# Top-16 search and decode of two heads at a time inside the query projection; a gather ring of twelve places

## The chip, the cores and the metric

One NeuronCore of a Trainium2 chip runs the whole step. The time is the device time of one execution in microseconds. Engines: TensorE (PE, weight loads PEld), VectorE (DVE), ScalarE (ACT), GpSimd (POOL) and SyncE (SP). POOL issues the row gathers, SP the blocks of weights, ACT the small loads and the stores.

## The reference

An inference step of a trunk of two layers over 128 context tokens (group "prompt") and 256 latent tokens (group "sample"), 1,024 channels, all in float32. Each layer does this, for either group:

```
h = rmsnorm(x) * (1 + sc1) + sh1;  u = h @ w_in              # 2,584 columns
y = [SSD scan | gated delta net | 2-D Fourier mix | windowed attention](u)
x = x + g1 * (y @ w_out);  h2 = rmsnorm(x) * (1 + sc2) + sh2
x = x + g2 * peer(h2)
```

`peer` picks experts by product keys. The query h2 @ w_q has 8 heads of two halves. Each half is scored against 128 keys and keeps its best 16; of the 16 x 16 sums of a head the best 16 remain, which gives 128 expert numbers and softmax gates for each token. Then out = sum over e of gate_e * gelu(h2 . U[e]) * V[e]. U and V have 16,384 rows of 1,024 float32 (4 KB) in each layer, and every token takes its own 128 rows of either.

## The kernel before

The tokens are three tiles of 128: t = 0 is the prompt, t = 1 and 2 are the sample. The work is four **units** `u` (`UNITS`): prompt layer 0, sample layer 0, prompt layer 1, sample layer 1. A unit's *mix* is all up to the expert numbers: `load`, `norm1`, `proj`, `intra`, `scan`, `fnet`, `attp`, `att`, `out`, `query`, `topk`. Its *expert part* comes later: for each tile a u phase (dots with U rows) and, after the GELU, a v phase (sum of V rows). Six tile passes q = 0 to 5 (1, 2, 1, 2 in the units) make twelve phases of 128 gathers.

**The gathers.** `item_rows` (L511 to L523) issues one indirect DMA for each of the 128 slots: one row for each partition, 128 rows of 4 KB. It fills place j of `ring` (8 places, `STEP`) and waits ahead of each for the place's last use (`rows_used[j]`, L518). u phase (`item_u`, L1863): DVE multiplies and sums each place with the tile's h2, which it has copied to PSUM `pv` (L1875, L1882). v phase (`item_v` on PE, L988): four places (a **piece**) are multiplied into `pv` with gate columns that ACT writes (`fill_wcol`); all four have to land before the second pass frees any. `item_end` (DVE, L1890) copies `pv` to `accv`, PE transposes it and DVE adds it to `xT`.

**The order.** Each engine's program is written out by hand. `schedule` puts the expert part of unit u - 1 (a *side list*: a u or v piece is four places) between the steps of unit u's mix; `SAMPLE_WEAVE` and `PROMPT_WEAVE` say how many pieces stand behind each step, `gap` runs them. An engine executes its own share of the pieces in that order: PE the v pieces, DVE the u pieces. Unit 0 carries the blocks of the modulation weights in that way, unit 1 one tile's expert part (64 pieces), unit 2 two tiles' (128), unit 3 one tile's (64). Unit 3's own two tiles are left for the end (**the tail**): u, u, v, v, with nothing beside them.

**Query and topk.** `st_query` on PE (L945): the normalised tokens are transposed back to rows (`h2`), then sixteen projections `j` of 128 columns and, after every fourth, `scores(k)` of two heads. DVE (L1776) does `top16` on each `scores(k)`: MAX8, FIND_INDEX8, MATCH_REPLACE8 over eight (sample) or four (prompt) rows of 128, twice. `st_topk(u, i)` on DVE (L1789) then works tile by tile on all eight heads: it builds the 72 candidate sums (L1799), takes their best 16 (`top16` again), decodes the position into two key numbers by comparing, multiplying and reducing (L1832 to L1840), writes `idxu` (L1846, which releases the tile's first gather), and finishes the gates. PE transposes the numbers for the v phase (L1024).

**SBUF.** Weight blocks of 1 MB stand in `wring` (two) and, ahead of the first gather, in the places of `ring` as well (`BORROWED` = 4). The space for the descriptors of POOL's DMAs is the default of 16,384 bytes of each partition.

## Time and profile before

| | |
|---|---|
| three runs | 3165.59, 3181.35, 3193.66 us; median 3181.35 |
| the profiled execution | 3171.95 us, its span 3170.1 us, mean granted clock 0.802 |
| busy: PE, DVE, POOL, ACT | 1905.3, 1708.2, 1459.5, 371.4 us |
| DMA | 959.28 MB, mean 303 GB/s; gathers 805.40 MB |
| first gather of q = 0, of q = 1, of q = 3, of q = 4 | 344.19, 963.12, 1775.6, 2400.68 us |
| last gather | 3149.26 us |

The page of a profile has the busy time of each engine, forty slices of the span, the DMA queues, the chain of waits that ended last, and groups of instructions with the idle time ahead of them. "Idle <- X" names what released the engine; "remote" is a release that the profile assigns to no instruction, "issue" one with none within the last microsecond. A gather is one DMA_INDIRECT instruction on POOL.

### The profile page before, as it was taken

The numbers are of one execution on the slowest core, as the hardware profiler recorded it, in microseconds if no ns is written. First come the engines' busy times: TensorE is split into PE (matmuls) and PEld (weight loads), VectorE is DVE, ScalarE is ACT, GpSimd is POOL, SyncE is SP. The second block draws the span as 40 slices with busy tenths as digits, with TensorE's granted clock in tenths as the row PEclk, the third lists the DMA queues.
The fourth block names the chain that finished last, engine by engine and source line by source line (L and its number), as shares of the span: only waits on it lengthen the run. The fifth ranks groups of instructions, "written<-read, shape, count | busy, mean of one in ns | idle before, by whom it ended". The sixth has DMA issues, their size and how long they took to land.

```text
span 3170.1 us, 27879 instructions
## 1 busy us (share of the span) xinstructions
PE 1905.3 (60%) x10194; PEld 1118.9 (35%) x10194; DVE 1708.2 (54%) x4042; ACT 371.4 (12%) x811; POOL 1459.5 (46%) x1540
## 2 busy tenths in 40 slices
PE   5978576677883231088787676677891000077787
PEld 3857465543652220043143365552660000011111
DVE  1613799842079989841105499852159888800000
ACT  2322221111111000010110121111110000000000
POOL 0000354335234666656654554335234666666665
PEclk8969697789996665599999797788995555599999
DMA  6558697558676999989999897558665999999898
GB/s 261 200 191 318 237 380 261 180 199 298 221 273 243 414 409 406 375 292 348 338 385 366 298 372 262 186 171 297 236 234 222 381 366 376 372 356 366 332 365 318
DMA packets 249064, 959.28 MB, mean 303 GB/s; under 512 B 32352, under 2 KB 33504, under 8 KB 231136
## 3 DMA queue, kind: packets, MB, share of 16 engines
q0 software_dynamic: 221184, 805.40, 68.3%
q1 hardware_dynamic: 19584, 142.62, 12.1%
q10 hardware_dynamic: 8160, 9.47, 0.8%
q8 instruction: 82, 1.34, 0.2%
q14 instruction: 54, 0.44, 0.0%
HBM read 955.02 MB, written 2.36 MB: 302 GB/s over the span
## 4 chain that ended last, share of the span: by engine, by line
PE 30%; DVE 21%; issue 20%; DMA 13%; POOL 8%; another core or an unknown queue 5%; ACT 2%; ACTq 1%; POOLq 0%; DVEq 0%
PE pb L545 20%; DMA sb_ring<-in_peer_v,sb_idxT 10%; PE pv L545 8%; POOL sb_ring L522 8%; DVE sb_ring L1882 8%; DMA sb_ring<-in_peer_u,sb_idxu 2%; PE pb L548 2%; DVE sb_big L1424 1%; DVE sb_big L1836 1%; DVE sb_big L1832 1%; DVE sb_big L1553 1%; DVE sb_big L1840 1%; DVE sb_pos L1766 1%; DMA sb_dec<-in_x_prompt 1%
## 5 line engine op out<-in xcount | busy, mean ns | idle before, releaser
L522 POOL DMA_INDIRECT sb_ring<-in_peer_u,sb_idxu x768 | 730.9, 952 | 963.7 <-PE pv L545 379.0
L522 POOL DMA_INDIRECT sb_ring<-in_peer_v,sb_idxT x768 | 728.4, 948 | 726.7 <-PE pv L545 459.1
L1882 DVE CUSTOM_DVE_ANT_0 sb_ring<-sb_ring,pv 128x1024 f32<-128x1024 f32 x768 | 907.3, 1218 | 64.7 <-DMA sb_ring<-in_peer_u,sb_idxu 34.5
L545 PE MATMUL pv<-sb_ring,sb_wcol 128*32 128x512 f32 x3072 | 746.7, 648 | 172.2 <-DMA sb_ring<-in_peer_v,sb_idxT 135.7
L545 PE MATMUL pb<-sb_hT,sb_wring 128*128 128x256 f32 (+1 forms) x1888 | 371.5, 359 | 72.7 <-issue 36.1
L545 PEld LDWEIGHTS pv<-sb_ring,sb_wcol 128*32 128x32 f32 x3072 | 136.4, 115 | 728.1 <-DMA sb_ring<-in_peer_v,sb_idxT 507.6
L545 PEld LDWEIGHTS pb<-sb_hT,sb_wring 128*128 128x128 f32 x1888 | 325.9, 207 | 121.9 <-issue 71.0
L545 PE MATMUL pb<-sb_big 128*128 128x128 f32 (+2 forms) x1888 | 254.5, 305 | 64.7 <-DVE sb_big L1553 44.2
L548 PE MATMUL pb<-sb_cst,sb_dots 128*128 128x128 f32 x6 | 2.9, 476 | 459.7 <-issue 356.6
L545 PEld LDWEIGHTS pb<-sb_big 128*128 128x128 f32 (+1 forms) x1888 | 245.8, 215 | 81.7 <-DVE sb_big L1553 48.2
L1895 DVE COPY sb_accv<-pv 128x1024 f32<-128x1024 f32 x6 | 7.3, 1222 | 431.1 <-PE pv L545 243.8
L548 PEld LDWEIGHTS pb<-sb_cst,sb_dots 128*128 128x128 f32 x6 | 1.1, 182 | 461.9 <-issue 357.0
L545 PE MATMUL pb<-sb_big,sb_cst 128*128 128x256 f32 (+2 forms) x272 | 100.6, 530 | 84.0 <-issue 32.2
L1038 ACT ACTIVATE sb_big<-pb 128x512 f32<-128x512 f32 (+3 forms) x184 | 85.1, 467 | 550.4 <-PE pb L545 382.5
L1761 DVE MAX8 sb_xe<-sb_dec 128x8 f32<-128x128 f32 x128 | 27.9, 281 | 207.5 <-ACT sb_cv L1038 106.1
L545 PE MATMUL pb<-sb_wring,sb_hT 128*128 128x256 f32 x336 | 86.7, 411 | 39.9 <-ACT sb_big L1038 22.1
L548 PE MATMUL pb<-sb_cst,sb_big 128*128 128x128 f32 x128 | 28.6, 354 | 119.8 <-DVE sb_big L1844 94.6
L545 PEld LDWEIGHTS pb<-sb_big,sb_cst 128*128 128x128 f32 x272 | 58.4, 249 | 117.9 <-issue 52.8
L1754 DVE SCALAR_TENSOR_TENSOR sb_xT<-pb,sb_modT,sb_xT 128x128 f32<-128x128 f32 (+1 forms) x32 | 13.4, 417 | 148.2 <-PE pb L545 107.4
L545 PEld LDWEIGHTS pb<-sb_wring,sb_hT 128*128 128x128 f32 x336 | 68.7, 207 | 55.4 <-issue 45.2
L1570 DVE TENSOR_TENSOR sb_big<-sb_big,pb 128x512 f32<-128x512 f32 x60 | 41.1, 685 | 69.4 <-PE pb L545 46.2
L1038 ACT ACT_TABLE_LOAD x54 | 69.3, 1283 | 4.2 <-DVE sb_epsc L1385 3.3
(226 smaller groups left out, 1704.2 us busy)
## 6 DMA issues: line engine op xcount, KB each, us to landing
sb_wring<-in_w_in_blocks SPq DMA_DIRECT2D x32, 1024.0 KB
sb_ring<-in_w_mod_blocks SPq DMA_DIRECT2D x30, 1024.0 KB, 5.1
sb_wring<-in_w_q_blocks SPq DMA_DIRECT2D x27, 1024.0 KB
sb_wring<-in_w_mod_blocks SPq DMA_DIRECT2D x18, 1024.0 KB
sb_wring<-in_w_out_blocks SPq DMA_DIRECT2D x13, 1024.0 KB
sb_ring<-in_peer_u,sb_idxu POOLq DMA_INDIRECT x768
sb_ring<-in_peer_v,sb_idxT POOLq DMA_INDIRECT x768
sb_ring<-in_w_in_blocks SPq DMA_DIRECT2D x8, 1024.0 KB, 5.8
```

Of the source, the lines that this page charges most:

```text
L522: pool.indirect_dma_start(ring[:, j, :], None, a["tab_" + kind][l_of(q)], bass.IndirectOffsetOnAxis(ap=of, axis=0)).then_inc(rows_in[j], 16)
L545: return nc.tensor.matmul(out, lhsT, rhs, start=start, stop=stop)
L548: return nc.tensor.transpose(out, in_, ident[0:in_.shape[0], 0:in_.shape[0]])
L1038: return nc.scalar.activation(out, in_, f, **kw)
L1424: last = stt(y, cin[:, k % 2, n:n + NC], convT[:, k, n:n + 1], y, ALU.mult, ALU.add)
L1553: return tt(dst, big_at(512 * d, 4, P), bc1(lvl[:, d, lv, :], 4), ALU.mult)
L1570: tt(x, x, pb[:, 2 + d, :], ALU.add).then_inc(*tick("x_ready", (u, i, d, lv)))
L1766: last = dve.max_index(idx(r)[:, lo:lo + 8], vals(r)[:, lo:lo + 8], rows(r))
L1832: last = tt(eq[:, :, z, 0:n], bc2(at[:, :, z], n), bc1(bc1(mark[:, 0:n], 8), 8), pick)
L1836: last = tt(eq[:, :, z, 0:n], eq[:, :, z, 0:n], of[:, :, 0:n].unsqueeze(2).to_broadcast((P, 8, 8, n)), ALU.mult)
L1840: last = dve.tensor_reduce(out[:, :, z], eq[:, :, z, 0:n], AX_X, ALU.add)
L1882: dve.tensor_tensor_reduce(out=ring[:, j, :], in0=ring[:, j, :], in1=pv[:, :, :].rearrange("p a b -> p (a b)"), scale=1.0, scalar=0.0, op0 ...
```

## The change

1. `ring` has 12 places (`RING`); a row r of the whole run stands in place r % 12, and all waits on rows go by `landed(r)` and `used(r)`. Until the first gather six places' worth of weight blocks, not four, stand in it.
2. To make room: `h2` has two tiles and not three (prompt and first sample tile share one), `accv` is half as wide (`item_end` copies and transposes in two turns), `modrow` and `cpad` lie in `cinS`, the topk buffers lie in `tok`, `pos` is half, and the descriptors' space is 8,192 bytes.
3. `quarter(u, k)` on DVE does candidates, best 16 and decode for the two heads of `scores(k)`, for all tiles of the unit, right behind their `top16` and inside the query projection. `st_topk` keeps the copy to `idxu`, the gates and the transposed numbers.
4. PE and ACT do `scores(k)` after projection 4k + 4, not after 4k + 5, and the transposes to `h2` after the last `scores`.
5. Weave: in a sample unit seven v pieces move from `scan`, `fnet`, `attp`, `att` to the query and topk, where there are 20 (13 before); in the prompt unit two move from `query` to `topk0`, ahead of the transposed numbers.

```
+RING = 12
...
-    "scan": ([1, 0, 1, 0, 1, 0, 1, 0], 2), "fnet": ([], 2), "attp": ([1], 2), "att0": ([0, 1, 1], 1), "att1": ([1, 1, 1], 1),
-    "query": ([3] + [0, 0, 0, 1] * 4, 0), "topk0": ([1, 0, 1, 0, 1, 0, 1, 0, 0, 0], 0), "topk1": ([1, 0, 1, 0, 0, 0, 0, 0, 0, 0], 0)}
+    "scan": ([0, 0, 1, 0, 1, 0, 1, 0], 1), "fnet": ([], 1), "attp": ([1], 1), "att0": ([0, 1, 1], 0), "att1": ([0, 1, 1], 0),
+    "query": ([3] + [0, 1, 1, 1] * 4, 1), "topk0": ([3], 0), "topk1": ([1], 0)}
...
-    "query": ([2] + [0, 1, 0, 1, 1, 1, 1, 1] + [0, 1] * 3, 1), "topk0": ([0, 1, 0, 1, 0, 1], 7)}
+    "query": ([2] + [0, 1] * 8, 0), "topk0": ([12], 0)}
...
-        cpad = sb("cpad", [P, DC, 32])
-        modrow = sb("modrow", [P, WB])
...
-        h2 = sb("h2", [P, 3, D])
-        ring = sb("ring", [P, STEP, D])
+        h2 = sb("h2", [P, 2, D])
+        ring = sb("ring", [P, RING, D])
...
-        accv = sb("accv", [P, D])
+        accv = sb("accv", [P, D // 2])
...
+        modrow = cinS[:, 0, 2:2 + WB]
+        cpad = cinS[:, 1, 2:2 + WB].rearrange("p (a b) -> p a b", b=32)
...
+        posf = topk[:, 544:672].rearrange("p (a b) -> p a b", b=64)
+        rise = topk[:, 672:736].rearrange("p (a b) -> p a b", b=16)
         c15 = sb("c15", [P, 1], U32)
+        idxrow = topk[:, 864:1120].rearrange("p (a b) -> p a b", b=SLOTS)
         pb = ctx.enter_context(nc.psum_tensor("pb", [P, 6, 512], F32))
...
+        def landed(r):
+
+            return rows_in[r % RING], 16 * (r // RING + 1)
+
+        def used(r):
+
+            return rows_used[r % RING], r // RING + 1
+
+        def h2_of(t):
+
+            return h2[:, max(t - 1, 0), :]
...
-                    j = s % STEP
-                    if n + s // STEP:
-                        pool.wait_ge(rows_used[j], n + s // STEP)
+                    j = (n + s) % RING
+                    if n + s >= RING:
+                        pool.wait_ge(*used(n + s - RING))
...
                 pe.wait_ge(*done("h_ready", (u, 1)))
-                for i in range(nt):
-                    for k in range(2):
-                        take([2 * i + k], ("h2_copied", (u, i, k)))
-                        for c in range(4):
-                            last = tr(pb[:, 2 * i + k, c * P:c * P + P], hT[:, 4 * k + c, i * P:i * P + P])
-                        last.then_inc(*tick("h2_full", (u, i, k)))
...
                         last.then_inc(*tick("q_full", (u, j)))
+                        if half == 0 and k and k % 2 == 0:
+                            scores(u, k // 2 - 1)
                         gap(u, "query", 1 + j)
                     release_block(b, "q_full", (u, j))
-                    if k and k % 2 == 0:
-                        scores(u, k // 2 - 1)
                 scores(u, 3)
+                for i in range(nt):
+                    for k in range(2):
+                        take([2 * i + k], ("h2_copied", (u, i, k)))
+                        for c in range(4):
+                            last = tr(pb[:, 2 * i + k, c * P:c * P + P], hT[:, 4 * k + c, i * P:i * P + P])
+                        last.then_inc(*tick("h2_full", (u, i, k)))
...
 
             def st_topk(u, i):
                 q = seq_tiles(u)[i][0]
-                for k in range(10):
-                    gap(u, f"topk{i}", k)
-                pe.wait_ge(*done("idx_rows", q))
+                gap(u, f"topk{i}", 0)
+                pe.wait_ge(*done("idx_rows", u))
                 take([4], ("idxT_copied", q))
-                tr(pb[:, 4, 0:P], posf[:, 0, :]).then_inc(*tick("idxT_full", q))
+                tr(pb[:, 4, 0:P], idxrow[:, i, :]).then_inc(*tick("idxT_full", q))
...
                 for j in range(16):
                     act.wait_ge(*done("q_full", (u, j)))
                     fn(big_at(0, 16, NC)[:, j, :], pb[:, 4 + j % 2, 0:NC]).then_inc(*tick("q_copied", (u, j)))
+                    if j and j % 4 == 0:
+                        scores(j // 4 - 1)
                     gap(u, "query", 1 + j)
-                    if j >= 5 and j % 4 == 1:
-                        scores(j // 4 - 1)
                 scores(3)
+                for i in range(nt):
+                    rows_back(i)
...
                     gap(u, "query", 4 * k + 4)
                     for i in range(nt):
                         dve.wait_ge(*done("s_copied", (u, i, k)))
-                    top16(lambda r: scr[r // 4][:, 4 * k + r % 4, :], 4 * nt, lambda r: v16[:, r // 4, 4 * k + r % 4, :],
-                          lambda r: i16u[:, r, :], lambda: None)
-                    dve.tensor_copy(i16f[:, 0:nt, 4 * k:4 * k + 4, :], i16u[:, 0:4 * nt, :].rearrange("p (i r) k -> p i r k", r=4)) \
-                        .then_inc(*step())
+                    top16(lambda r: scr[r // 4][:, 4 * k + r % 4, :], 4 * nt, lambda r: v16[:, k, r, :], lambda r: i16u[:, r, :])
+                    dve.tensor_copy(i16f[:, k, 0:4 * nt, :], i16u[:, 0:4 * nt, :]).then_inc(*step())
                     dve.wait_ge(*stepped())
-
-            def st_topk(u, i):
-                g, l, nt, NC, c0 = dims(u)
-                t = GROUP_TILES[g][i]
-                points = iter(range(10))
-                cand = attnT[:, 0, :, :].rearrange("p a b -> p (a b)")[:, 0:8 * NCELLS].rearrange("p (h c) -> p h c", h=8)
-                v = v16[:, i, :, :].rearrange("p (h t) k -> p h t k", t=2)
+                    quarter(u, k)
+
+            def quarter(u, k):
+
+                nt = dims(u)[2]
+                nh = 2 * nt
+                v = v16[:, k, 0:2 * nh, :].rearrange("p (h t) e -> p h t e", t=2)
+                num = i16f[:, k, 0:2 * nh, :].rearrange("p (h t) e -> p h t e", t=2)
                 for a0, a1, width, at in CELLS:
                     rows = a1 - a0
-                    last = tt(cand[:, :, at:at + rows * width].rearrange("p h (a b) -> p h a b", b=width),
+                    last = tt(cand[:, 0:nh, at:at + rows * width].rearrange("p h (a b) -> p h a b", b=width),
                               bc2(v[:, :, 0, a0:a1], width),
-                              v[:, :, 1, 0:width].unsqueeze(2).to_broadcast((P, 8, rows, width)), ALU.add)
+                              v[:, :, 1, 0:width].unsqueeze(2).to_broadcast((P, nh, rows, width)), ALU.add)
+                dve.tensor_copy(rise[:, 0:nh, 0:1], num[:, :, 0, 0:1])
+                last = tt(rise[:, 0:nh, 1:16], num[:, :, 0, 1:16], num[:, :, 0, 0:15], ALU.subtract)
                 last.then_inc(*step())
                 dve.wait_ge(*stepped())
-                top16(lambda r: cand[:, r, :], 8, lambda r: best[:, r, :], lambda r: pos[:, 1, 16 * r:16 * r + 16],
-                      lambda: gap(u, f"topk{i}", next(points)))
-
-                ts(pos[:, 0, :], pos[:, 1, :], float(CELLS[1][3]), None, ALU.is_ge).then_inc(*step())
+                top16(lambda r: cand[:, r, :], nh, lambda r: best[:, k, r, :], lambda r: pos[:, 1, 16 * r:16 * r + 16])
+
+                n = 16 * nh
+                ts(pos[:, 0, 0:n], pos[:, 1, 0:n], float(CELLS[1][3]), None, ALU.is_ge).then_inc(*step())
                 dve.wait_ge(*stepped())
...
                 for s in range(2):
-                    gap(u, f"topk{i}", next(points))
-                    eq = big_at(0, P, 16).rearrange("p (h s) k -> p h s k", h=8)
-                    at = posf[:, s, :].rearrange("p (h s) -> p h s", h=8)
-                    out = hexp[:, s, :].rearrange("p (h s) -> p h s", h=8)
-                    mark, of, pick = ((con("cell_rows"), rise[:, :, :], ALU.is_ge), (con("iota16"), num[:, :, 1, :], ALU.is_equal))[s]
+                    eq = big_at(4096, 4, 16, 16)[:, 0:nh]
+                    at = posf[:, s, 0:n].rearrange("p (h s) -> p h s", s=16)
+                    out = hexp[:, s, 0:n].rearrange("p (h s) -> p h s", s=16)
...
-                    for z, n in halves:
-                        last = tt(eq[:, :, z, 0:n], bc2(at[:, :, z], n), bc1(bc1(mark[:, 0:n], 8), 8), pick)
+                    for z, m in halves:
+                        last = tt(eq[:, :, z, 0:m], bc2(at[:, :, z], m), bc1(bc1(mark[:, 0:m], 8), nh), pick)
...
+                two = hexp[:, :, 0:n].rearrange("p s (i h) -> p s i h", i=nt)
+                last = stt(idxrow[:, 0:nt, 32 * k:32 * k + 32], two[:, 0], float(NKEYS), two[:, 1], ALU.mult, ALU.add)
+                last.then_inc(*(tick("idx_rows", u) if k == 3 else step()))
+
+            def st_topk(u, i):
+                g, l, nt, NC, c0 = dims(u)
+                t = GROUP_TILES[g][i]
                 q = seq_tiles(u)[i][0]
-                stt(posf[:, 0, :], hexp[:, 0, :], float(NKEYS), hexp[:, 1, :], ALU.mult, ALU.add).then_inc(*tick("idx_rows", q))
-                dve.wait_ge(*done("idx_rows", q))
-                dve.tensor_copy(idxu[:, t, :], posf[:, 0, :]).then_inc(*tick("idx_ready", q))
+                if i == 0:
+                    dve.wait_ge(*done("idx_rows", u))
+                dve.tensor_copy(idxu[:, t, :], idxrow[:, i, :]).then_inc(*tick("idx_ready", q))
                 gt = gatew[:, t, :].rearrange("p (h s) -> p h s", h=8)
-                tt(gt, best[:, :, :], best[:, :, 0:1].to_broadcast((P, 8, 16)), ALU.subtract) \
+                own = best[:, :, 2 * i:2 * i + 2, :]
+                tt(gt.rearrange("p (k h) s -> p k h s", k=4), own, own[:, :, :, 0:1].to_broadcast((P, 4, 2, 16)), ALU.subtract) \
                     .then_inc(*tick("best_shifted", (u, i)))
-                gap(u, f"topk{i}", 9)
+                gap(u, f"topk{i}", 0)
                 dve.wait_ge(*done("idxT_full", q))
                 dve.tensor_copy(idxT[:, t, :], pb[:, 4, 0:P]).then_inc(*tick("idxT_copied", q))
                 dve.wait_ge(*done("gate_exp", (u, i)))
...
-                dve.wait_ge(rows_used[STEP - 1], rows_before(phase_of["v", q]) + STEPS)
-                if q:
-                    dve.wait_ge(*done("acc_full", (q - 1, 1)))
-                dve.tensor_copy(accv[:, :].rearrange("p (a b) -> p a b", a=2), pv[:, :, :]).then_inc(*tick("v_summed", q))
+                dve.wait_ge(*used(rows_before(phase_of["v", q]) + SLOTS - 1))
+                for k in range(2):
+                    if q or k:
+                        dve.wait_ge(*done("acc_full", (q, 0) if k else (q - 1, 1)))
+                    dve.tensor_copy(accv[:, :], pv[:, k, :]).then_inc(*tick("v_summed", (q, k)))
...
-        nc = _bacc.Bacc("TRN2", target_bir_lowering=False, num_devices=1)
+        nc = _bacc.Bacc("TRN2", target_bir_lowering=False, num_devices=1, dynamic_dma_scratch_size=8192)
```

## Rows read from the trace of the kernel before

**Rows 1.** Busy times by stage: us, engines (instructions), PEclk, DMA share, GB/s

```profile
963.00:1344.00 381.00, 75.66 (x330) 63.11 (x322) 347.92 (x668) 26.16 (x56) 243.00 (x256) 0.58 0.97 381
1344.00:1775.00 431.00, 345.94 (x1873) 145.47 (x1874) 111.22 (x364) 43.78 (x116) 243.53 (x256) 0.95 0.92 342
1775.00:2400.00 625.00, 462.03 (x2391) 322.09 (x2393) 386.33 (x977) 101.51 (x203) 245.06 (x256) 0.85 0.70 252
2400.00:2776.00 376.00, 4.08 (x25) 1.99 (x17) 333.89 (x599) 1.90 (x3) 241.46 (x256) 0.51 0.94 355
2776.00:3150.00 374.00, 291.43 (x1008) 51.84 (x1008) 7.88 (x19) 7.03 (x35) 240.59 (x257) 0.96 0.96 357
```

**Rows 2.** The page's DMA queues: packets, MB, share of 16 engines' span

```profile
q0 software_dynamic: 221184, 805.40, 68.3%
```

**Rows 3.** Timeline of POOL: start, duration, idle before

```profile
2457.61 0.94 POOL L522 DMA_INDIRECT sb_ring<-in_peer_u,sb_idxu  x1 [0.30 <-issue]
2428.99 0.94 POOL L522 DMA_INDIRECT sb_ring<-in_peer_u,sb_idxu  x1 [17.65 <-DVE sb_dots L1882]
```

**Rows 4.** Timeline of DVE and POOL in a stretch with waits

```profile
2657.34 1.22 DVE L1882 CUSTOM_DVE_ANT_0 sb_ring<-sb_ring,pv 128x1024 f32<-128x1024 f32 x1
2662.80 1.22 DVE L1882 CUSTOM_DVE_ANT_0 sb_ring<-sb_ring,pv 128x1024 f32<-128x1024 f32 x1 [0.48 <-issue]
...
2663.06 0.94 POOL L522 DMA_INDIRECT sb_ring<-in_peer_u,sb_idxu  x1 [1.86 <-remote]
```

**Rows 5.** POOL's waits: stretches 963:1344, 1344:1776, 2400:2776, 2776:3170 (us, times, longest)

```profile
POOL sb_ring L522 <- DVE sb_dots L1882: 49.6, 36, 17.7
...
POOL sb_ring L522 <- PE pv L545: 116.6, 42, 10.0
...
POOL sb_ring L522 <- remote: 58.7, 90, 1.9
...
POOL sb_ring L522 <- PE pv L545: 44.3, 38, 9.1
```

**Rows 6.** Busy times of short stretches, columns as in Rows 1

```profile
1030.00:1060.00 30.00, 12.44 (x62) 11.71 (x63) 27.47 (x52) 4.39 (x10) 19.57 (x22) 0.67 1.02 420
...
2445.00:2470.00 25.00, 0.00 (x0) 0.00 (x0) 24.72 (x41) 0.00 (x0) 18.78 (x20) 0.50 1.03 420
2500.00:2530.00 30.00, 0.00 (x0) 0.00 (x0) 25.99 (x43) 0.00 (x0) 20.68 (x22) 0.50 0.98 373
```

**Rows 7.** DMA of the stretch 963:1775

```profile
DMA packets 78396, 292.38 MB, mean 360 GB/s; under 512 B 9840, under 2 KB 10096, under 8 KB 75420
```

**Rows 8.** Timeline of DVE in unit 3's query and topk

```profile
2311.58 0.87 DVE L1761 MAX8 sb_xe<-sb_dec 128x8 f32<-128x128 f32 x4 [38.55 <-ACT sb_cv L1038]
...
2346.91 0.87 DVE L1761 MAX8 sb_xe<-sb_dec 128x8 f32<-128x128 f32 x4 [7.17 <-ACT sb_cv L1038]
...
2356.93 0.47 DVE L1787 CAST sb_ke<-sb_i16u 128x128 f32<-128x128 uint32 x1
...
2396.10 0.23 DVE L1846 CAST sb_idxu<-sb_big 128x128 uint32<-128x128 f32 x1
...
2420.16 0.23 DVE L1846 CAST sb_idxu<-sb_big 128x128 uint32<-128x128 f32 x1
```

**Rows 9.** Timeline of PE in unit 3's query

```profile
2337.19 7.17 PE L545 MATMUL pb<-sb_hT,sb_wring 128*128 128x256 f32 x32
2344.20 1.95 PE L545 MATMUL pb<-sb_keysT,sb_big 128*128 128x128 f32 x16
...
2352.99 1.92 PE L545 MATMUL pv<-sb_ring,sb_wcol 128*32 128x512 f32 x16
```

**Rows 10.** PE's waits: stretches 628:838 and 2061:2264

```profile
PE pv L545 <- DMA sb_ring<-in_peer_v,sb_idxT: 13.6, 19, 2.7
...
PE pv L545 <- DMA sb_ring<-in_peer_v,sb_idxT: 12.0, 17, 1.9
```

**Rows 11.** Timeline of POOL: the first gather of all

```profile
344.19 1.08 POOL L522 DMA_INDIRECT sb_ring<-in_peer_u,sb_idxu  x1 [343.74 <-PE pv L545]
```

136 lines of the change are left out of this document (66 added, 70 removed).

## The prediction

> **What bounds it now.** I read the windows by stage first, then the queues, then the gaps of POOL, then the timelines around them. By stage [rows 1] the run falls into stretches of two kinds. From 963 to 1775 and from 2400 to 3150 the DMA engines are busy 92 to 97% of the time at 342 to 381 GB/s, while no compute engine is full. These are the two stretches with 512 gathers each. Between them, 1775 to 2400, DMA is at 70% and the mix sets the pace. The first 344 us have no gather at all [rows 11]. So two quite different gains are possible: a denser gather stream, and a shorter mix.
>
> The gathers are 805.40 MB [rows 2]; divided by twelve phases of 128 that is 524,288 bytes each. When POOL waits for nothing it issues one every 0.94 + 0.30 = 1.245 us [rows 3], which is 421 GB/s, and the DMA engines keep up: 420 GB/s in 2445 to 2470, and in 1030 to 1060, where weights flow too [rows 6]. Yet 2500 to 2530 moves 373 GB/s. There POOL waits for its place. In [rows 4] its gather at 2663.06 starts 0.26 us after DVE has begun a dot at 2662.80, although the place it fills was used by the dot that started at 2657.34, four dots earlier, and ended at 2658.56. The release of a place thus reaches POOL some 4.5 us late, so that of eight places about four are really in flight. Four gathers per some 5.6 us is 1.40 us each, and 524,288 bytes in 1.40 us is 374 GB/s, the rate of that window. The releases called "remote" add up to 58.7 us in the tail's u phases [rows 5]. In v phases all four places of a piece come free at once, and POOL's waits for PE take their place: 44.3 us in the tail, 116.6 in 1344 to 1776 with its 42 waits, where PE is inside the query and projections [rows 5]. At a head of a u phase POOL stands 17.7 us [rows 3, 5]: DVE is finishing topk and the u pieces start late.
>
> **The parts, each in us against the profiled execution's own 3171.95** (9 under the median of the runs, 0.3%).
>
> (a) Unit 0, −8. Its topk stands after the last weights' work and ends with the expert numbers near 344 [rows 11]. Done in quarters, three of four heads' pairs are ready before the last projection. In a prompt quarter (one tile) the work is some 12 us by half of what a sample quarter costs below, and the last of it is what stays. Bounds 0 (PE's modulation blocks, which release the first gather, are as late as before) to −20.
>
> (b) Seven v pieces leave scan, fnet and attention in units 1 and 3 and stand where PE waits for DVE. A piece is 16 matmuls with 1.92 us [rows 9], so 7 × 1.92 × 2 = −27. What would eat it: PE is then fuller in the query. A projection pair is 3.5 us by half of the 7.17 for 32 [rows 9]; a quarter holds four projections' worth, one set of scores 1.95 and three pieces, 4 × 3.5 + 1.95 + 3 × 1.92 = 21.7. DVE in a quarter does top16 with its copy, 2346.91 to 2357.40, 10.5, and a quarter of both tiles' decode. One tile's eight heads took 24.06 (2396.10 to 2420.16 [rows 8]), so two tiles' two heads are 12.0; together 22.5. The two are even, and the query does not lengthen by more than some 4. Behind it the old topk went tile by tile for about 48 us of DVE; afterwards only one last quarter is left. The old scores of the last heads ended at 2346 [rows 9], and the numbers stood at 2396 and 2420. New, by my estimate: the last scores come at about the same time less what (b) saves, the last quarter takes 22.5 and the gates follow.
>
> (c) PE waits for v rows ahead of the query 13.6 and 12.0 us [rows 10]. With twelve places the rows are further ahead, and fewer pieces stand there. I take −14; bounds 0 and −26.
>
> (d) First gather of the next unit earlier, as its numbers no longer wait for a second tile's decode on DVE: −4 in each of units 1 and 3, −8; bounds 0 to −12. DVE also starts its u pieces near 2406 rather than 2427, which belongs to (f).
>
> (e) Unit 2, 963 to 1775, 812 us for 512 gathers and 292.38 MB [rows 7]. Lower bound: all of that at 420 GB/s is 696, −116. Upper bound: only the head stall of 17.7 goes, −18. Twelve places put eight, not four, really in flight during u phases, which removes the "remote" waits and most of the short waits for DVE. In v phases four more places cover 4 × 1.245 = 5 us of each wait for PE; with 42 waits of 2.8 us on average and 10.0 at the longest [rows 5], half of the 116.6 survives because PE's order stays. I take a bit over half of the way, −63.
>
> (f) Tail, 750 us for 512 gathers, 1.465 each. Nothing stands beside it. Bounds: at 1.245 each 637, −112; with the head stall alone −17. Waits for a place go almost wholly; phase changes and the first rows of each phase remain, so I take 1.30 each, 666, with some 4 us lost where numbers of the next tile are awaited: −80.
>
> (g) item_end in two turns: PE has to wait for DVE's copy of either half. Six of them, under 1 us each, most beside gathers: +5, bounds 0 and +10. Halved descriptor space: at zero in the sum, covered by POOL being at 0.94 of 1.245 us; if the cover is gone this is rival D. Six borrowed places instead of four for weights in unit 0: zero, as the first gather is released by PE's work and not by a block [rows 11]; bounds 0 and −5. Transposes to h2 after the query: their DVE or ACT copies now lie ahead of the first dot, some 4 × 0.5 us (0.47 for 128x128 in [rows 8] is the nearest row, so up to 2 each), hidden while the first rows are in flight for some 5.6 us; uncovered, they cost 2 to 8 at two heads. The prompt unit's two pieces ahead of its transposed numbers delay those by 2 × 1.92, and they are wanted only a u phase later.
>
> Sum: −8 −27 −14 −8 −63 −80 +5 = −195, so 2977, and against the median 2986. I say **2980**.
>
> **Rivals.**
>
> A. The 373 GB/s is what the chip gives to gathers that stand alone, and 1.40 us is its pace, not POOL's waits. For it: the share of DMA is 0.98 in that window. Against it: 420 in 2445 to 2470, also gathers alone, and the pattern of starts in [rows 4]. Then the tail gets only from 1.465 to 1.40, −32, unit 2 −45, and the sum is −8 −27 −14 −8 −45 −32 +5 = −129: 3043. Chance 0.16.
>
> F. The mean of the long stretches, 355 to 360 GB/s [rows 1, 7], is a ceiling, and the 420 of 25 or 30 us is paid back later. For it: the stretches with and without weights have nearly the same mean. Against it: 2500 to 2530 and the u phases of the tail show POOL waiting on places and not on a full queue. Then (e) and (f) are zero and the sum is −57 + 5 = −52: 3120. Chance 0.03. The Trainium skill ("DMA: Bandwidth & Descriptors", section "Where 436 GB/s comes from") has such a rule: between HBM and SBUF a limit of about 358 GB/s for a core binds. The windows at 420 [rows 6] go against it here.
>
> B. The query becomes the hold-up: DVE's quarters of 22.5 against PE's 21.7 leave every projection pair behind DVE, and units 1 and 3 give back what (b), (c) and (d) save. Then −8 −63 −80 +5 = −146: 3026. Chance 0.06.
>
> C. The ring brings the head stalls only, as v phases are held by PE and u phases by the rate of DVE's releases, whatever the depth: (e) −18 and (f) −17, with the mix gains 57 and +5: −87, 3085. Chance 0.05.
>
> E. The waits change places (numbers earlier, but PE's pieces later, the gathers stop as often as before), −30 to +30, 3142 to 3202. Chance 0.06.
>
> D. Slower. Half the space for descriptors lets POOL hold fewer gathers at once. A gather is 221,184 / 1,536 = 144 packets [rows 2]. If the smaller space holds three gathers, at a time in flight of some 5.5 us (four in 5.6, above), the pace is 1.83 us: the tail becomes 512 × 1.83 = 937, +187, unit 2 +125, and units 1 and 3 (128 × 2 gathers each in over 600 us) stay. With the rest −52: +260, 3432. It decides below four in flight; the place is POOL's issue, which would then last longer than 0.94 us. Chance 0.07.
>
> Beside D: the Trainium skill ("DMA: Bandwidth & Descriptors", section "The descriptor swizzle") spreads a transfer over sixteen engines, and the trace agrees with its 144 = 16 × 9 packets a gather. "SBUF — State Buffer" puts the reserve for descriptors at 16 KiB in each partition; what the half of it holds, no row of this trace shows.
>
> **Chances.** Forecast 0.57, A 0.16, F 0.03, B 0.06, C 0.05, E 0.06, D 0.07. About 1% is what a measurement of this kernel can tell from no change. Faster: 0.57 + 0.16 + 0.03 + 0.06 + 0.05 = 0.87; same 0.06; slower 0.07. For the forecast alone the bounds of (e) and (f) give 2890 to 3065, taken half-way as both ends together are unlikely: 2915 to 3040. To hold 8 in 10 the range must take in A and B, and all but C's outer side: 2915 to 3090.
>
> **What the profile after would show.** (a) First gather near 336, not 344. (b), (d) the first gather of q = 1 and of q = 3 after 963 − 30 and, counted from the start of its unit, some 25 sooner; DVE's quarter near 22 us, without idle time of PE in front of a scores. (c) PE's waits for v rows before the query under 5 us in either stretch. (e) u phases of unit 2 without releases called "remote", and its stretch about 750 us. (f) GB/s in the tail's u phases of 410 or more and no window near 373; the tail about 670. Head stall at the first u piece: gone, as DVE begins its dots within 8 us of the first landing. (D) POOL's DMA_INDIRECT at more than 0.94 us, with idle time for "issue".
>
> It is wrong if windows of full gathering stay at 373 with twelve places (A), if DVE's quarters hold PE (B), or if POOL's time for one gather grows (D).

## The result and the profile after

The changed kernel takes 3078.33 us (median of 10 runs, 3061.34 to 3084.89) against 3183.67 before (10 runs): ratio 0.9669, 95% interval 0.9644 to 0.9693, so 105 us or 3.3% faster. Its profiled execution is 3075.55 us with a span of 3073.8, 96 under the 3171.95 before. The forecast was 2980, so about half of the expected gain came, inside the range of 2915 to 3090.

The first gathers of the tiles divide either execution into the same stretches. All times are in us, from POOL's timeline:

| stretch | before | after | forecast of the step | measured |
|---|---|---|---|---|
| unit 0, up to the first gather | 344.2 | 359.6 | −8 | +15 |
| unit 1, to the first gather of q = 1 | 618.9 | 599.4 | with unit 3: −49 | −20 |
| unit 2, to the first of q = 3 | 812.5 | 766.5 | −63 | −46 |
| unit 3, to the first of q = 4 | 625.1 | 595.9 | | −29 |
| tail, to the end of the last gather | 749.5 | 732.8 | −80 | −17 |
| behind it | 20 | 20 | +5 | 0 |

The same table of a repeated execution of the changed kernel (the last experiment) has 358.4, 598.2, 769.4, 597.5 and 734.3. Experiments 4, 5, 6 and 9 below change nothing ahead of the tail; with them unit 1 takes 591.1 to 604.1 us, unit 2 758.6 to 774.4 and unit 3 596.0 to 600.5. So a difference of less than some 10 us in a stretch says little by itself, and in unit 0 one of 5 neither, as is seen below.

The windows of the profile after, by stage, with the columns of [rows 1]; the fourth and the fifth are the tail's u and v phases:

```profile
959.00:1320.00 361.00, 74.01 (x334) 62.34 (x334) 320.70 (x593) 26.52 (x57) 239.57 (x256) 0.57 1.01 401
1320.00:1725.00 405.00, 316.61 (x1863) 150.60 (x1863) 125.92 (x446) 43.89 (x116) 243.15 (x257) 0.91 0.95 364
1725.00:2321.00 596.00, 437.08 (x2396) 322.33 (x2396) 411.74 (x1103) 100.25 (x202) 246.73 (x257) 0.84 0.72 265
2321.00:2678.00 357.00, 5.45 (x26) 1.96 (x26) 302.79 (x523) 2.21 (x4) 239.50 (x256) 0.50 0.98 371
2678.00:3054.00 376.00, 282.30 (x1019) 50.87 (x1020) 12.43 (x26) 7.03 (x35) 239.93 (x257) 0.95 0.95 359
```

The u phases of unit 2 now move 401 GB/s (381 before), but the tail's u phases 371 and its v phases 359: the rate of before [rows 1, 6], with half as many places more. POOL's waits in 2321 to 2678 and then in 2678 to 3060, in us in total, times, longest, answer to the last lines of [rows 5]:

```profile
POOL sb_ring L540 <- remote: 57.0, 85, 1.9
...
POOL sb_ring L540 <- DVE sb_gatew L1870: 19.6, 1, 19.6
...
POOL sb_ring L540 <- remote: 49.8, 24, 3.5
POOL sb_ring L540 <- PE pv L563: 13.7, 2, 9.7
```

The releases called "remote" were 58.7 us in the u phases and are 57.0; in the v phases the name has changed from PE to "remote", and the sum has not fallen (63.5 us against 44.8). What has gone is the head stall of 17.65 [rows 3]. DVE starts its first dot ten microseconds behind the first gather, so POOL never stands there (POOL's row has its start, duration and the idle time before it; the 19.56 is its wait for the numbers):

```profile
2321.39 0.94 POOL L540 DMA_INDIRECT sb_ring<-in_peer_u,sb_idxu  x1 [19.56 <-DVE sb_gatew L1870]
...
2331.31 1.22 DVE L1906 CUSTOM_DVE_ANT_0 sb_ring<-sb_ring,pv 128x1024 f32<-128x1024 f32 x1
```

That stall is all that the tail gained: its first u phase takes 177.2 us and took 193.4, while the three others are within 3 us of before. And the pattern of [rows 4] is there unchanged, in the middle of the tail's second u phase:

```profile
2598.91 1.22 DVE L1906 CUSTOM_DVE_ANT_0 sb_ring<-sb_ring,pv 128x1024 f32<-128x1024 f32 x1 [0.20 <-issue]
2599.17 0.94 POOL L540 DMA_INDIRECT sb_ring<-in_peer_u,sb_idxu  x1 [0.49 <-remote]
2600.06 0.08 DVE L1906 DVE_READ_ACCUMULATOR2_ANT sb_dots<- 128x1 f32 x1
2600.31 1.22 DVE L1906 CUSTOM_DVE_ANT_0 sb_ring<-sb_ring,pv 128x1024 f32<-128x1024 f32 x1 [0.17 <-issue]
2600.57 0.94 POOL L540 DMA_INDIRECT sb_ring<-in_peer_u,sb_idxu  x1 [0.46 <-remote]
```

A dot starts, 0.26 us later a gather, 1.40 us later the next pair. Counted from the head of the phase the dot is now the one eight places back and not four, although the gather needs the place of the twelfth. The dots of the two places that these gathers fill had ended at 2593.68 and 2595.88, 5.5 and 4.7 us before the gathers started:

```profile
2593.60 0.08 DVE L1906 DVE_READ_ACCUMULATOR2_ANT sb_dots<- 128x1 f32 x1
...
2595.80 0.08 DVE L1906 DVE_READ_ACCUMULATOR2_ANT sb_dots<- 128x1 f32 x1
```

Four more places have only moved the pair four further apart.

One thing did change. These are DVE's waits in most of the tail's second u phase, before (2615 to 2775) and after (2516 to 2677):

```profile
DVE sb_ring L1882 <- DMA sb_ring<-in_peer_u,sb_idxu: 10.2, 21, 1.0
DVE sb_ring L1882 <- issue: 6.4, 19, 0.9
```

```profile
DVE sb_ring L1906 <- issue: 18.3, 47, 1.3
```

With eight places 21 dots waited for their row to land (23 in run 1 below, which has eight places and the new order). With twelve none does: the rows are there. Yet DVE stands idle 47 times, for a reason that the profile does not name, and the pace is the same.

### The profile page after: what moved, and what is told of

The parts are those of the page before. It is cut to its first block, busy times and chain, and to the rows that moved or that the text cites. A ratio compares the mean times of both kernels' runs of the same rounds, so it can differ in the third digit from the quotient of the medians.

```text
span 3073.8 us, 28125 instructions
## 1 busy us (share of the span) xinstructions
PE 1828.1 (59%) x10194; PEld 1130.3 (37%) x10194; DVE 1728.4 (56%) x4297; ACT 369.5 (12%) x811; POOL 1454.9 (47%) x1540
## 4 chain that ended last, share of the span: by engine, by line
DVE 34%; PE 23%; another core or an unknown queue 22%; issue 9%; POOL 7%; ACT 2%; DMA 2%; ACTq 0%; DVEq 0%; SPq 0%; POOLq 0%
PE pb L563 16%; DVE sb_ring L1906 15%; POOL sb_ring L540 7%; PE pv L563 6%; DVE sb_i16u L1786 2%; DVE sb_big L1445 2%; PE pb L566 1%; DVE sb_xe L1782 1%; DVE sb_big L1846 1%; DVE sb_big L1850 1%; DVE sb_tok L1854 1%; DMA sb_dec<-in_x_prompt 1%; DVE sb_dec L1535 1%; DVE sb_pos L1786 1%
## 5 line engine op out<-in xcount | busy, mean ns | idle before, releaser
L1906 DVE CUSTOM_DVE_ANT_0 sb_ring<-sb_ring,pv 128x1024 f32<-128x1024 f32 x768 | 893.9, 1217 | 64.4 <-issue 60.0
L563 PE MATMUL pv<-sb_ring,sb_wcol 128*32 128x512 f32 x3072 | 638.3, 647 | 105.8 <-DMA sb_ring<-in_peer_v,sb_idxT 69.4
L563 PE MATMUL pb<-sb_hT,sb_wring 128*128 128x256 f32 (+1 forms) x1888 | 383.0, 365 | 111.6 <-DMA sb_wring<-in_w_in_blocks 37.4
L563 PEld LDWEIGHTS pv<-sb_ring,sb_wcol 128*32 128x32 f32 x3072 | 125.5, 115 | 553.1 <-DMA sb_ring<-in_peer_v,sb_idxT 315.3
L1920 DVE COPY sb_accv<-pv 128x512 f32<-128x512 f32 x12 | 8.3, 690 | 386.9 <-PE pv L563 357.8
L563 PE MATMUL pb<-sb_big,sb_cst 128*128 128x256 f32 (+2 forms) x272 | 107.1, 560 | 69.4 <-ACT sb_big L1057 21.6
L1591 DVE TENSOR_TENSOR sb_big<-sb_big,pb 128x512 f32<-128x512 f32 x60 | 41.1, 686 | 61.8 <-PE pb L563 57.1
L1593 DVE TENSOR_TENSOR sb_big<-sb_big,pb 128x512 f32<-128x512 f32 x72 | 49.1, 684 | 39.7 <-PE pb L563 20.1
```

The source lines that it names most:

```text
L563: return nc.tensor.matmul(out, lhsT, rhs, start=start, stop=stop)
L1591: tt(x, x, pb[:, 2 + d, :], ALU.add).then_inc(*tick("x_ready", (u, i, d, lv)))
L1593: tt(xt, xt, pb[:, 4 + d, :], ALU.add).then_inc(*tick("xt_ready", (u, i, d, lv)))
L1906: dve.tensor_tensor_reduce(out=row, in0=row, in1=pv[:, :, :].rearrange("p a b -> p (a b)"), scale=1.0, scalar=0.0, op0=ALU.mult, op1=ALU.a ...
```

## The experiments

**1 and 2. Eight places, and the old space for descriptors.**

```
-RING = 12
+RING = 8
... and in the second also
-dynamic_dma_scratch_size=8192
+dynamic_dma_scratch_size=16384
```

> The changed kernel with a ring of eight places instead of twelve; query order, weave and the descriptors' space stay as changed. The changed kernel took 3075.55 us in its profile, 96 less than before: unit 0 +15, units 1 and 3 -20 and -29, unit 2 -46, the tail -17. Theory R (the twelve places buy what unit 2 gained and nothing in the tail, where only the late start of the first dots went): unit 2 returns to about 790 from 767, the tail stays within 5 of its 733, the whole is 3095 to 3110. Theory N (the ring buys nothing anywhere, all of the gain is the query's order): within 8 of 3076. Theory T (the twelve places do feed the tail, and something else takes it back): the tail grows by 20 or more, the whole over 3115.

> As the run with eight places, and the descriptors' space at 16,384 bytes of each partition as in the kernel before. If the halved space holds gathers back (rival D in a mild form), the tail, which moved 373 GB/s in both kernels, gets faster than in the run with eight places by 20 us or more. If the space is without effect, as the sum of the prediction had it, the two agree within 5 us.

Measured: 3071.90 and 3072.06 us, ratios to the kernel before 0.9704 (0.9669 to 0.9740) and 0.9708 (0.9670 to 0.9746), beside 0.9669 and, repeated, 0.9662 with twelve places. By stretches unit 2 is 786.4 and 783.1 (766.5 and 769.4 with twelve), the tail 730.5 and 729.0 (732.8, 734.3). Runs 3 and 4 below have twelve places and the same unit 2, and were measured beside these two: they take 763.6 and 758.6 us there. So the twelve places are worth 14 to 20 us in unit 2 by the first comparison and 20 to 28 by the closer one, and nothing in the tail, as theory R has it. In the whole this is 0.4%, and the intervals of the ratios overlap. Units 1 and 3 are no longer with eight places (592.6 and 598.9, 591.2 and 593.1 us) than with twelve. The halved space for descriptors costs nothing: 0.16 us between the two medians. Rival D is out, also in a mild form.

**3. The seven pieces back where they were.**

```
-    "scan": ([0, 0, 1, 0, 1, 0, 1, 0], 1), "fnet": ([], 1), "attp": ([1], 1), "att0": ([0, 1, 1], 0), "att1": ([0, 1, 1], 0),
-    "query": ([3] + [0, 1, 1, 1] * 4, 1), "topk0": ([3], 0), "topk1": ([1], 0)}
+    "scan": ([1, 0, 1, 0, 1, 0, 1, 0], 2), "fnet": ([], 2), "attp": ([1], 2), "att0": ([0, 1, 1], 1), "att1": ([1, 1, 1], 1),
+    "query": ([3] + [0, 0, 0, 1] * 4, 1), "topk0": ([3], 0), "topk1": ([2], 0)}
```

> The changed kernel with the seven v pieces of a sample unit back in scan, fnet and attention, 13 and not 20 in query and topk. The prediction priced them at 1.92 us each, 27 us in units 1 and 3, and 14 us for PE's waits on rows. If the pieces are free in the query because DVE's quarters hold PE there, units 1 and 3 together get 27 to 40 longer and the whole is about 3105 to 3115. If the pieces cost in the query what they cost elsewhere, within 5 of 3076.

Measured: 3133.72 us, ratio 0.9892 (0.9845 to 0.9939), 0.022 or some 70 us above the changed kernel; in the profiled executions 56. Unit 1 takes 627.7 us and unit 3 630.6, 28 and 35 more than after, or 37 and 32 more than in run 4, which was measured beside it; unit 2 (763.6) and the tail (730.9) do not move. The pieces' new place is thus the greatest part of the whole gain. It also shows what all the rest of the change does to these units without them: unit 1 is 9 us and unit 3 5 us longer than before the change.

DVE's rows say where the time goes. The search of the query's first quarter is done 536.0 us into unit 1 and 538.8 us into unit 3, against 511.1 and 510.9 in the changed kernel. So 25 and 28 us arise ahead of the query, where the seven pieces stand again: 3.6 to 4 us each, not 1.92. PE's v matmuls in these steps (count, busy us, mean ns, idle ahead of them) explain most of it. In the kernel before, 628 to 838; in this run, 636 to 846; in the changed kernel, 638 to 848:

```profile
L545 PE MATMUL pv<-sb_ring,sb_wcol 128*32 128x512 f32 x337 | 68.9, 702 | 17.4 <-DMA sb_ring<-in_peer_v,sb_idxT 13.6 <-issue 3.0 <-ACT sb_wcol L1038 0.8
```

```profile
L563 PE MATMUL pv<-sb_ring,sb_wcol 128*32 128x512 f32 x304 | 52.3, 731 | 4.7 <-DMA sb_ring<-in_peer_v,sb_idxT 2.1 <-ACT sb_wcol L1057 0.8 <-issue 0.8
```

```profile
L563 PE MATMUL pv<-sb_ring,sb_wcol 128*32 128x512 f32 x272 | 41.3, 745 | 1.6 <-ACT sb_wcol L1057 0.8 <-ACT sb_solW L1057 0.7
```

Before there are 337 / 16 = 21 pieces of 3.3 us busy and 0.65 us of waiting for rows, 3.9 each. In this run there are 19 of 2.75 and 0.11, 2.9 each. In the changed kernel there are 17 of 2.4 us, and PE waits for no row. The 1.92 of [rows 9] is a piece whose rows have all been there for long. Seven pieces at 2.9 are 20 us of the 25 and 28; no row accounts for the rest.

**4. Plain loads beside the tail's gathers.** On SP, after its last block:

```
+                for e in range(32):
+                    sp.wait_ge(*used(rows_before(8) + 8 * e + 7))
...
+                    sp.dma_start(wring[:, 0, 0:4, :]..., a["w_mod_blocks"][0, e % 24][:, 0:4 * WB]).then_inc(extra_in, 16)
```

> The changed kernel, and in the two u phases of the tail a plain load of half a megabyte (4 KB rows, 128 partitions) beside every eighth gather, 32 in all, 16.8 MB that nobody reads. The u phases take 357 us for 256 gathers, at 373 GB/s. Theory B (the DMA engines are the bound at 373 GB/s when gathers stand alone, rival A): 16.8 MB more at that rate is 45 us more, and the tail goes from 733 to about 778. Theory H (the engines could move 420 GB/s and are short of issued gathers; the waits come from elsewhere): the two u phases grow by 10 us or less, the rate in them rises to 400 to 420 GB/s, and 4 KB packets longer than the usual 159 ns become fewer.

Measured: 3057.58 us, ratio 0.9663 (0.9616 to 0.9710), no slower than the changed kernel. The two u phases take 176.4 and 178.5 us with the loads, 177.2 and 179.4 without. Two windows of the middle of the second u phase, the kernel with loads first, then the changed kernel as repeated:

```profile
2550.00:2650.00 100.00, 0.00 (x0) 0.00 (x0) 85.94 (x143) 0.00 (x0) 67.01 (x72) 0.50 1.03 420
```

```profile
2550.00:2650.00 100.00, 0.00 (x0) 0.00 (x0) 84.35 (x143) 0.00 (x0) 66.54 (x72) 0.50 0.98 370
```

Both have 72 gathers in 100 us, 1.39 us each, but the DMA engines move 420 instead of 370 GB/s. The share of 0.98 in the second is no sign of a bound: 50 GB/s fit in beside it. Rival A is out, and F with it, since 419 or 420 GB/s now stand in every window of 90 us from 2320 to 2680 and nothing is paid back. The limit of about 358 GB/s between HBM and SBUF of the Trainium skill ("DMA: Bandwidth & Descriptors", section "Where 436 GB/s comes from") does not show on this core, which runs alone.

**5. Half of the consumer's work.** In the tail's phases the dot and the v matmuls take half of the columns.

```
+                            wide = 512 if p >= 8 else 1024
                             dve.tensor_tensor_reduce(out=row[:, 0:wide], in0=row[:, 0:wide], ...
+                                wide = 256 if phase_of["v", q] >= 8 else 512
                                 last = mm(pv[..., k, 0:wide], ..., ring[:, r % RING, k * 512:k * 512 + wide], ...
```

> The changed kernel; in the tail's four phases the dot on DVE and the v matmuls on PE take half of each row's columns (that half of the result is left out), while the gathers bring whole rows as before. The run with loads beside the gathers showed that the DMA engines can move 420 GB/s there and that gathers do not slow down. Theory C (the consumer sets the pace: a dot that has to wait for its row costs 1.22 us and an idle 0.17, 1.40 in all, against 1.14 where it does not wait): the u phases of the tail fall from 177 and 179 us to about 160 (POOL's 1.245 a gather), 420 GB/s with no releases called remote; the v phases from 186 to about 165 if PE's piece is their pace. Theory S (a lag in the hand-over of places, whatever the work): all four within 4 us of 177 to 189.

Measured (this run, 6 and 9 leave out a part of the result and were executed once each: 3074.32, 3073.88 and 3084.82 us): 177.5, 179.7, 185.6 and 185.6 us for the four phases (177.2, 179.4, 186.5 and 188.7 with the whole work). The dot takes 0.69 us instead of 1.22, and the pair keeps its 1.40 us:

```profile
2571.76 0.69 DVE L1908 CUSTOM_DVE_ANT_0 sb_ring<-sb_ring,pv 128x512 f32<-128x512 f32 x1 [0.61 <-issue]
2572.02 0.94 POOL L540 DMA_INDIRECT sb_ring<-in_peer_u,sb_idxu  x1 [0.46 <-remote]
2572.49 0.08 DVE L1908 DVE_READ_ACCUMULATOR2_ANT sb_dots<- 128x1 f32 x1
2573.18 0.69 DVE L1908 CUSTOM_DVE_ANT_0 sb_ring<-sb_ring,pv 128x512 f32<-128x512 f32 x1 [0.61 <-issue]
2573.45 0.94 POOL L540 DMA_INDIRECT sb_ring<-in_peer_u,sb_idxu  x1 [0.49 <-remote]
```

Theory C, that a dot which waits costs 1.40 and sets the pace, falls for the u phases: DVE now stands idle 0.61 us in every round. What the kernel leaves out makes the v phases faster by 1 to 3 us only.

**6. Half of the bytes.** In the tail a gather takes rows of 2 KB.

```
+                    if phase_of[kind, q] >= 8:
+                        tab, wide = tab.rearrange("n (a b) -> (n a) b", b=512), 512
```

> The changed kernel; in the tail each gather brings rows of 2 KB instead of 4 KB (half of the work's operands is left out), dots and matmuls still take 1,024 columns. DMA engines are then half idle. Theory C: the u phases stay at 175 to 180 us, as the dots have the same length. If the landing of a row were in the loop (four gathers in flight, 5.5 us each), gathers land sooner and the u phases fall to POOL's 160.

Measured: 177.2, 180.0, 184.0 and 183.8 us. The window 2550 to 2650 has 72 gathers again, at half of the rate:

```profile
2550.00:2650.00 100.00, 0.00 (x0) 0.00 (x0) 84.33 (x141) 0.00 (x0) 67.70 (x72) 0.50 0.67 187
```

So the pace does not hang on the time that the bytes need. This outcome was the one that theory C named; the run before it had already gone against C, so it stands for no more than that.

**7. Dots by four.**

```
+                            if j % HB == 0:
+                                for ahead in range(HB - 1, -1, -1):
+                                    dve.wait_ge(*landed(r + ahead))
```

> The changed kernel, with one edit in the u phases: DVE waits for four rows at once and then does four dots, so that only the first of four can be held by a wait; a ring of twelve has room for it. Theory C: a dot costs (1.40 + 3 x 1.14) / 4 = 1.20 us, under POOL's 1.245: the tail's u phases go from 356 to about 322 us together, those of unit 2 from 360 to about 330, in all -40 to -65 us, and 420 GB/s in the tail's u phases. Theory S (hand-over lag): places are freed later than now, the u phases get longer or stay, 0 to +20 us.

Measured: 3092.48 us, ratio 0.9719 (0.9696 to 0.9742), slower than the changed kernel by 0.5%. The tail's u phases are 177.6 and 180.0 us; units 1 and 3 are 604.3 and 602.4, at or just above the upper end of what their unchanged code took elsewhere. C's 322 us did not come.

**8. The prompt's decode in halves.** The decode of a prompt unit runs on four heads after the second and the fourth `scores`, and unit 0's last modulation blocks stand ahead of the transposed numbers.

```
-    add("topk0", [0], 2, 4)
+    add("topk0", [0], 6, 0)
...
+                    kk, r0 = (k, 0) if nt == 2 else (k // 2, 4 * (k % 2))
...
+                    if nt == 2 or k % 2:
+                        quarter(u, kk)
```

> The changed kernel, but in the prompt units the decode works on four heads at a time instead of two, and in unit 0 the last blocks of the modulation weights are done ahead of the transposed numbers. Unit 0 got 15 us longer by the change: the numbers are ready 12.6 us later (353.37 against 340.76), since a decode of two heads of one tile costs DVE 8.7 us, four of them 34.8 against 22.3 in one, and two blocks follow. If that is the cause, the first gather is at 340 to 347 us instead of 359.6, and unit 2 gains up to 5 more: -12 to -22 us in all. If PE or the blocks set the end of unit 0, the first gather stays above 352.

Measured: 3074.99 us, ratio 0.9659 (0.9626 to 0.9693), the same as the changed kernel. The first gather is at 350.6 us (347.4 in run 11, which has the same edit). The other kernels with twelve places have an untouched unit 0 and show how far it scatters: nine executions from 351.3 to 362.3, mean 357.0. So the edit gives some 6 to 10 us at that place, less than expected, and no gain that the whole shows. It changes two things at once, and which of them gave this is not shown. The cause that it was aimed at stands in the changed kernel's DVE rows:

```profile
302.14 0.20 DVE L1805 CAST sb_ke<-sb_i16u 128x64 f32<-128x64 uint32 x1
...
316.25 0.20 DVE L1805 CAST sb_ke<-sb_i16u 128x64 f32<-128x64 uint32 x1
...
353.37 0.23 DVE L1867 CAST sb_idxu<-sb_tok 128x128 uint32<-128x128 f32 x1
```

One prompt quarter takes 14.1 us without a gap, 5.4 of search and 8.7 of decode. In the kernel before the numbers were written at 340.76:

```profile
318.23 0.20 DVE L1787 CAST sb_ke<-sb_i16u 128x64 f32<-128x64 uint32 x1
...
340.76 0.23 DVE L1846 CAST sb_idxu<-sb_big 128x128 uint32<-128x128 f32 x1
```

There the decode of all eight heads took 22.3 us at once; four times 8.7 is 34.8, 12.5 more, and the numbers came 12.6 later.

**9. Nobody uses the rows.** In the tail's second u phase the dots are left out, and POOL waits for the landing of the gather twelve back. In its second v phase a gather has 64 rows.

```
+                    rows = 64 if p == 11 else P
+                    if p == 9 and s >= RING:
+                        pool.wait_ge(*landed(n + s - RING))
```

> The changed kernel; in the tail's second u phase nobody uses the rows: no dots (left out), and POOL waits, ahead of a gather, only for the landing of the one twelve back; in the tail's second v phase a gather brings 64 rows instead of 128 (the other half of the tokens is left out). Ring depth, the descriptors' space, loads beside, half of the bytes and half of the work at the consumer all left the tail's phases at 177 to 189 us. Theory P (POOL's own making of descriptors is the bound; 0.94 us is what the profile shows of it, and about 1.39 what it takes in the long run): the phase without users stays at 175 to 180 us, and the one with 64 rows falls well under 1.245 x 128 = 159 us. Theory S (the hand-over of places through semaphores costs the difference to 1.245): the phase without users takes 160 us, the one with 64 rows stays at about 185.

Measured: the phase without users takes 160.0 us, 1.25 a gather, at 410 GB/s; the one with 64 rows 183.8. The windows of the two phases:

```profile
2513.00:2673.00 160.00, 0.00 (x0) 0.00 (x0) 10.39 (x17) 0.31 (x1) 119.35 (x128) 0.50 1.02 410
2882.00:3065.00 183.00, 144.28 (x533) 28.40 (x533) 3.74 (x11) 3.42 (x17) 113.50 (x128) 0.95 0.82 191
```

and POOL's waits in 2512 to 2680, where "issue" is its usual 0.30 a gather:

```profile
POOL sb_ring L545 <- issue: 37.8, 124, 0.3
POOL sb_ring L545 <- remote: 4.0, 4, 1.7
```

Theory P falls: POOL can issue 128 gathers in a row at 1.245 us with the same space for descriptors, the same ring and the same bytes. What goes when nobody uses the rows is the wait for the release of a place, and with it 18 of 178 us. The run takes away two things at once, the dots and the releases by a compute engine. The v phases, where DVE has nothing to do, lose time to waits for places too, but in another form: 24 "remote" waits of 2.1 us on average, where the u phases have 85 of 0.7. So the releases are what all slow phases have in common, and it is not shown that they alone are the cause. A run in which DVE does its dots and POOL does not wait for them would tell; there is none.

**10 to 12. More pieces in the query, both edits together, and the changed kernel again.**

```
-    "scan": ([0, 0, 1, 0, 1, 0, 1, 0], 1), "fnet": ([], 1), "attp": ([1], 1), "att0": ([0, 1, 1], 0), "att1": ([0, 1, 1], 0),
-    "query": ([3] + [0, 1, 1, 1] * 4, 1), ...
+    "scan": ([0, 0, 0, 0, 1, 0, 1, 0], 1), "fnet": ([], 0), "attp": ([1], 1), "att0": ([0, 0, 1], 0), "att1": ([0, 0, 1], 0),
+    "query": ([3] + [1, 1, 1, 1] * 4, 1), ...
```

> The changed kernel with four more v pieces of a sample unit in the query (sixteen and not twelve after the projections), one fewer in scan, fnet and in either attention step. Putting the first seven back cost 28 and 35 us in units 1 and 3, about 4 to 5 us for each, so four more would bring 16 to 20 us in either unit as long as PE keeps pace: a quarter on PE would be 14.3 + 1.95 + 4 x 1.92 = 24 us against DVE's 23.4. Theory V (pieces are free up to DVE's time): -25 to -40 us. Theory W (PE becomes the bound of the query): the last quarter later by 10 us or more in each unit, and the whole within 10 us of the changed kernel.

> Both edits that may beat the changed kernel: four more v pieces in the sample unit's query, and the prompt's decode by four heads with the last modulation blocks ahead of the transposed numbers. If the two add up, -30 to -45 us against the changed kernel run beside it; the part of the prompt's decode showed 9 us at the first gather.

> The changed kernel itself, unedited, on the same chip as the three others, as the measure for them: ratio to before 0.964 to 0.970. Its spread also says what 10 us are worth here.

Measured: 3089.64, 3079.61 and, for the changed kernel, 3076.82 us; ratios 0.9710 (0.9669 to 0.9750), 0.9684 (0.9649 to 0.9718) and 0.9662 (0.9625 to 0.9699). Units 1 and 3 are 603.0 and 605.5 us with four more pieces and 606.1 and 605.9 with both edits, against 598.2 and 597.5 beside them. The window 2230 to 2305 lies in unit 3's query; first with more pieces, then the changed kernel:

```profile
2230.00:2305.00 75.00, 74.56 (x466) 48.01 (x468) 67.84 (x365) 11.09 (x29) 47.49 (x50) 1.00 1.02 416
```

```profile
2230.00:2305.00 75.00, 71.69 (x431) 43.45 (x424) 71.84 (x395) 11.28 (x26) 42.67 (x44) 1.00 0.97 369
```

PE is busy 99% of it and DVE 90%, where both stand at 96% in the changed kernel. This is theory W, though the last quarter comes only 5 to 6 us later with four more pieces and not the 10 that W named. The change had put about as many pieces there as DVE's time covers. None of the versions beats the changed kernel.

## Why the prediction was right, and where it was not

The direction and the range held; the sum did not, and it is nearer to rival C's 3085 (chance 0.05) than to the forecast's 2980. The forecast alone was given 2915 to 3040, and the measured time lies outside that; the range held because it had been stretched to take in rivals A and B. (That span is itself off: the bounds of (e) and (f) give 2892 to 3085, not 2890 to 3065.) Step by step, (a) came 23 us short, (e) 17 and (f) 63, the 5 of (g) did not come, and (b) to (d) came out right as a sum only.

(f) is the step that failed. "Waits for a place go almost wholly" was worth 63 of its 80 us, and it is untrue: the tail gained 17, which is the head stall, the bound that the step had named. The step took the late release in [rows 4] for the thing that holds POOL, which run 9 bears out as far as it goes, and for a lag of fixed length that more places would cover. That it is not: with twelve places the gather still starts with a dot, one that is eight back. The sentence "of eight places about four are really in flight" also suggested that depth was short, and depth was not: half of the bytes, half of the work and eight or twelve places all give 1.39 us. The four places more went into rows that had landed and stood waiting for their dot. The sign that the prediction had set for rival A, windows near 373 GB/s with twelve places, did come (371), and A is still not the cause (run 4): the sign could not tell A from any other thing that keeps the pace at 1.39.

(e), −63 forecast, −46 measured. Eight places give 26 to 29 of it, so the twelve brought 14 to 20, or 20 to 28 beside runs 3 and 4, of the 45 us that the step had put on them. Where weights flow beside the gathers the extra places do help: the u phases of unit 2 went from 380 to 361 us, and with eight places they are 367 and 363, so most even of that came from the earlier dots. The rest is in the v phases, 431 us before, 418 and 419 with eight places and 405 after. The step let half of the 116.6 us of waits for PE [rows 5] survive; 93.2 did, under two names:

```profile
POOL sb_ring L540 <- PE pv L563: 51.4, 16, 9.5
POOL sb_ring L540 <- remote: 41.8, 25, 3.5
```

(b), (c) and (d), −49 forecast and −49 measured in units 1 and 3, which is no credit to any of them: their errors cancel. The points of DVE's timeline take them apart. All are in us from the unit's first gather; a quarter's search ends with the `CAST` to `sb_ke`, the numbers come with the `CAST` to `sb_idxu`:

| | unit 1: before | run 3 | after | unit 3: before | run 3 | after |
|---|---|---|---|---|---|---|
| first quarter's search done | 540.1 | 536.0 | 511.1 | 546.0 | 538.8 | 510.9 |
| last quarter's search done | 589.0 | 613.8 | 585.5 | 594.9 | 616.6 | 581.9 |
| first tile's numbers | 614.1 | 627.2 | 599.0 | 620.5 | 630.1 | 595.4 |
| first gather of the next unit | 618.9 | 627.7 | 599.4 | 625.1 | 630.6 | 595.9 |

(c), −14 forecast: with the pieces in their old place (run 3) the first quarter is 4 and 7 us earlier than before, 11 together, and PE waits 2.1 and 2.7 us for rows instead of 13.6 and 12.0. That is about as forecast. But with eight places and the new weave PE waits 6.2 and 5.9 us, and the units are no longer than with twelve. So no part of the gain in units 1 and 3 is shown to need the twelve places.

(b), −27 forecast, 63 by run 3: 25 and 28 ahead of the query, the rest in it. The mechanism was right and the size off: the price of a piece was taken from a row where its rows had long landed; the place that it left gave back 3.6 to 4 us.

(d), −8 forecast, missed in sign. From the first quarter's search to the next unit's first gather there were 79 us in either unit; in run 3, with as many pieces there, there are 92, so +26 for the two. Part of this is step (b)'s "the query does not lengthen by more than some 4": from first to last quarter there were 49 us, and there are 74 and 71 after, 78 in run 3. The next unit's first gather needs the numbers of one tile only. The old order gave them after one tile's decode; in the new one DVE decodes both tiles in every quarter, and three of the four quarters lengthen the query. What the end gains, 25 us from the last search to the numbers before and 13.5 after, is less. The prediction had misread [rows 9] here: the scores that end at 2346 are the third of four. The last stand behind them, and the last search ends at 2370.54 (before), or at 2307.42 (after):

```profile
2354.84 2.05 PE L545 MATMUL pb<-sb_keysT,sb_big 128*128 128x128 f32 x16
...
2370.54 0.23 DVE L1787 CAST sb_ke<-sb_i16u 128x128 f32<-128x128 uint32 x1
```

```profile
2307.42 0.23 DVE L1805 CAST sb_ke<-sb_i16u 128x128 f32<-128x128 uint32 x1
```

The sample quarter itself was 23.4 us for the forecast 22.5, from the changed kernel's rows, and DVE has no gap in it:

```profile
2236.35 0.23 DVE L1805 CAST sb_ke<-sb_i16u 128x128 f32<-128x128 uint32 x1
...
2259.72 0.23 DVE L1805 CAST sb_ke<-sb_i16u 128x128 f32<-128x128 uint32 x1
```

That is rival B's picture, DVE holding the query. A part of its price was paid, the 26 us above; the rest was not, as the moved pieces fill PE's time beside DVE.

(a), −8 forecast, +15 measured (+13 by the mean of nine). The prompt quarter was put at 12 us, half of a sample quarter; it is 14.1: instructions at half the width do not take half the time (the compares of its decode take 1.42 us where those of a sample quarter, as many of them, take 2.22). And nothing was charged for doing in four parts, at 34.8 us, what was done at once in 22.3. DVE has no gap in these four quarters, and that came out in full.

(g): the descriptors' space at nothing is right (run 2). `item_end` was not tried by itself; the 20 us behind the last gather are the same, and its +5 is not seen.

Still open is why the release of a place comes when it does. Shown is, for the tail's u phases, that most of POOL's waits end with the start of a dot that uses another place, that the pace is 1.39 us a gather whatever the ring, the bytes, the loads beside and the consumer's work, that with twelve places the dots stand idle as well although their rows have landed, and that without dots and releases the pace is 1.25.

## What to carry to other kernels

A share of 0.98 for the DMA engines and a steady rate are not yet a bound: add a load that nobody needs and see whether the work beside it slows down. Before more buffers are bought, work out from the consumer's and the landing's rows how many are needed; if the present number covers that and the producer still waits, it is not depth that is short. A sign that is to tell a rival from the forecast has to be one that no third cause can give. Price work that is moved by what it costs in the place that it leaves, and work that is cut into parts by a row of that width, not by a share of the whole.
